# A bidirectional encoder block with expert-choice routing on 8 cores: the output projection is spread tile by tile between the next block's gates, and the copies of expert weights are moved out of the convolution

**Profiler page.** One profiled execution on the slowest core, in us unless ns is written; L12 is line 12 of the kernel. 1 busy time (PEld: TensorE's weight loads), 2 busy tenths in 40 slices (PEclk: granted clock), 3 DMA queues, 4 the chain that ended last, 5 costly groups with the idle time before them and its releaser, 6 DMA issues.

```text
span 2475.3 us, 26446 instructions; the slowest of 8 cores (2391.7 to 2475.3 us)
## 1 busy us (share of the span) xinstructions
PE 1692.7 (68%) x8552; PEld 788.6 (32%) x8552; DVE 1073.1 (43%) x1306; ACT 742.6 (30%) x1125; POOL 424.0 (17%) x569
## 2 busy tenths in 40 slices
PE   3682968776838887300049988989899995676764
PEld 2341433332424343200024434444344442222221
DVE  4632634446534443599942222222223221455555
ACT  2131523322324232243012121221222221556564
POOL 3221201111211000100011212211222121122221
PEclk8896988897969998655569989989999997878787
DMA  9959878796498777993017788777987856133331
GB/s 219 163 80 112 155 141 188 154 162 97 72 123 132 126 127 133 169 285 144 0 35 182 219 248 222 210 210 215 272 226 224 237 117 160 59 114 105 106 109 57
DMA packets 192181, 378.06 MB, mean 153 GB/s; under 512 B 27056, under 2 KB 99376, under 8 KB 192048
## 3 DMA queue, kind: packets, MB, share of 16 engines
q0 software_dynamic: 86880, 130.60, 35.9%
q1 hardware_dynamic: 105168, 245.78, 31.7%
HBM read 376.89 MB, written 142.61 MB: 210 GB/s over the span
## 4 chain that ended last, share of the span: by engine, by line
PE 37%; DMA 30%; DVE 18%; issue 7%; ACT 6%; POOL 1%; DVEq 0%; SPq 0%; ACTq 0%; POOLq 0%
DMA x_scr<-ye,idxT 12%; PE ps L572 12%; PE ps L772 5%; PE ps L778 5%; DMA v_scr<-vst 3%; DVE ti L1292 3%; DVE affT L1294 3%; DVE tv L1290 3%; PE ps L789 3%; PE ps L655 3%; DMA XA<-x 3%; PE ps L806 3%; DMA h_scr<-h2t 3%; DMA vS<-v_scr 3%; DMA XS<-x 2%
## 5 line engine op out<-in xcount | busy, mean ns | idle before, releaser
L772 PE MATMUL ps<-xgT,we 128*128 128x512 bf16 x1024 | 254.7, 394 | 34.1 <-ACT ye L1017 33.0
L572 PE MATMUL ps<-hT,Wgate 128*128 128x512 bf16 x1024 | 247.4, 399 | 3.7 <-ACT h2T L897 3.7
L778 PE MATMUL ps<-xgT,we 128*128 128x512 bf16 x1024 | 246.6, 384 | 0.0
L789 PE MATMUL ps<-we,hidT 128*128 128x512 bf16 x1024 | 228.5, 385 | 11.8 <-DVE hidT L1326 11.8
L536 POOL DMA_INDIRECT x_scr<-ye,idxT x64 | 102.5, 1602 | 629.1 <-DVE ye L1338 284.3
L1338 DVE TENSOR_SCALAR ye<-ps,tvT 128x512 f32<-128x512 f32 x64 | 48.1, 751 | 345.5 <-DMA x_scr<-ye,idxT 255.4
L806 PE MATMUL ps<-Wpg,h3T 128*128 128x512 bf16 x512 | 169.7, 491 | 38.2 <-DVE pT L1365 38.2
L1326 DVE TENSOR_TENSOR hidT<-ps,sge 128x512 bf16<-128x512 f32 x128 | 87.5, 689 | 235.6 <-PE ps L778 170.7
L739 PE MATMUL ps<-ident_f,tif 32*128 32x32 f32 x4 | 1.0, 394 | 235.4 <-DVE tif L1296 235.4
L772 PEld LDWEIGHTS ps<-xgT,we 128*128 128x128 bf16 x1024 | 101.7, 100 | 165.4 <-issue 53.3
L572 PEld LDWEIGHTS ps<-hT,Wgate 128*128 128x128 bf16 x1024 | 104.0, 102 | 136.5 <-issue 28.0
(11 more groups left out here) (148 smaller groups left out, 2436.1 us busy)
## 6 DMA issues: line engine op xcount, KB each, us to landing
we<-w SPq DMA_DIRECT2D x30, 2048.0 KB, 16.2
stg<-w_exp_gate SPq DMA_DIRECT2D x24, 1024.0 KB
stg<-w_exp_up SPq DMA_DIRECT2D x24, 1024.0 KB
stg<-w_exp_down SPq DMA_DIRECT2D x24, 1024.0 KB
w<-w_exp_gate POOLq DMA_DIRECT2D x20, 1024.0 KB, 26.0
w<-w_exp_up POOLq DMA_DIRECT2D x20, 1024.0 KB, 28.4
w<-w_exp_down POOLq DMA_DIRECT2D x20, 1024.0 KB, 29.7
XC<-x SPq DMA_DIRECT2D x32, 512.0 KB, 13.9
```

The costliest lines, as they stand in the source:

```text
L572: r = e.matmul(psf(bk), lhsT=W[:, k, c0:c0 + 128], rhs=hT[:, k, b * 512:(b + 1) * 512], start=(k == 0), stop=(k == 7))
L772: r = e.matmul(psf(bk), lhsT=Wg[:, k, fs], rhs=xgT[:, k, :], start=(k == 0), stop=(k == 7))
L778: r = e.matmul(psf(bk), lhsT=Wu_[:, k, fs], rhs=xgT[:, k, :], start=(k == 0), stop=(k == 7))
L789: r = e.matmul(psf(bk), lhsT=hidT[:, f, q * 128:(q + 1) * 128], rhs=Wd[:, f, h * 512:(h + 1) * 512], start=(f == 0), stop=(f == 7))
```

**Old kernel.**

| | before |
|---|---|
| time, median of 3 runs | 2489.96 us (2483.0 to 2601.09) |
| the profiled execution | 2477.01 us, span 2475.3 us (slowest core) |
| spans of the 8 cores | 2391.7 to 2475.3 us |
| TensorE matmuls busy | 1692.7 us, 68% |
| VectorE, ScalarE, GpSimd busy | 43%, 30%, 17% |
| the chain that ended last, by engine | PE 37%, DMA 30%, DVE 18%, issue 7%, ACT 6% |
| software queue (copies, gathers, scatters) | 130.60 MB, 35.9% of 16 engines' span |
| hardware queue (all other loads and stores) | 245.78 MB, 31.7% |

**Task.**

```python
h = rms_norm(x, norm1_g)                       # x: 2 sequences x 2048 tokens x 1024 per core
z = h @ w_in                                   # [glu_a | glu_b | pool_in | gate_conv | gate_pool]
gates = sigmoid(z[..., c3:] + b_gate)
y_conv = conformer_conv(glu_a, glu_b, ...)     # GLU, depthwise conv 31, LayerNorm, silu, 512 -> 1024
y_pool = multiscale_pool(pool_in, w_pool, pool_scale)
merged = gates[..., :D] * y_conv + gates[..., D:] * y_pool
x = x + merged @ w_out                         # the output projection
hn = rms_norm(x, norm2_g)
aff = softmax(hn @ w_router)                   # 16 experts
top_val, top_idx = top_k(aff.T, 256)           # per sequence, each expert picks 256 tokens
hid = silu(hn[top_idx] @ w_gate[e]) * (hn[top_idx] @ w_up[e])
x[top_idx] += (hid @ w_down[e]) * top_val
x = x + sigmoid(rms_norm(x, norm3_g) @ w_pg + b_pg) * rms_norm(p @ w_ple, ple_norm_g)
out = rms_norm(x, final_g)
```

**Patch.** Four things are changed. (1) `mgs` has two buffers, and tile i of block b is worked off after every second gate step of block b + 1; the last block's four tiles follow the last gates. To make room, `XC` has three buffers (four before) and `hb` two (four before), and the squares go to a buffer `junk`. (2) Copies are no longer issued in the convolution; one is issued per tile, except the last three of the first sequence, and what is left after the last tile in one go. A copy's last dimension is limited to 1024 instead of 2048. (3) Eight experts are copied instead of ten, and the expert loads wait for each copy by itself instead of all. (4) The loads of `Wgate` stand behind the first sequence's norms instead of between them; the second load of `Wu` stands behind the last tile instead of tile 11.

```diff
-COPIED = (2, 3, 5, 6, 8, 9, 11, 12, 14, 15)
+COPIED = (2, 4, 6, 8, 10, 12, 14, 15)
+def tiles3(n, q):
+    return sum(i % 16 % 3 == q for i in range(n))
...
-    hb = [rc.take("hb%d" % i, [128, D], BF16) for i in range(4)]
-    XC = [None, None] + [rc.take("XC%d" % i, [128, D], F32) for i in (2, 3)]
+    hb = [rc.take("hb%d" % i, [128, D], BF16) for i in range(2)]
+    XC = [None, None, rc.take("XC2", [128, D], F32)]
+    mgs = [None, rc.take("mg1", [128, 8, 512], BF16)]
...
 # SyncE
             for i in range(16):
                 t = 16 * s + i
-                if i >= 2 and i + 2 < 16:
-                    load_xc(i + 2)
-                if s + 1 < NSEQ and i + 4 < 16:
-                    load_next(i + 4)
-                e.wait_ge(C["x1a"], 2 * (t + 1))
-                e.dma_start(out=X1_ph[s, i], in_=XC[i % 4][:]).then_inc(C["x1st%d" % (i % 4)], 16)
+                if s + 1 < NSEQ and i + 2 < 16:
+                    load_next(i + 2)
                 if i >= 1:
                     store_h2(t - 1)
+                    if i + 2 < 16:
+                        load_xc(i + 2)
+                e.wait_ge(C["x1a"], 2 * (t + 1))
+                e.dma_start(out=X1_ph[s, i], in_=XC[i % 3][:]).then_inc(C["x1st%d" % (i % 3)], 16)
...
-        for j in range(4):
-            e.wait_ge(C["cv%d" % j], 16 * NCOPY // 4)
         for x_ in range(NE):
...
                 if x_ in COPIED:
+                    k = COPIED.index(x_)
+                    for c in (2 * (3 * k + m), 2 * (3 * k + m) + 1):
+                        e.wait_ge(C["cv%d" % (c % 4)], 16 * (c // 4 + 1))
...
 # GpSimd
-                e.dma_start(out=W16[m][k, r, :], in_=W32[m][COPIED[k], r, :], max_dma_last_dim=2048).then_inc(...)
+                e.dma_start(out=W16[m][k, r, :], in_=W32[m][COPIED[k], r, :], max_dma_last_dim=1024).then_inc(...)
...
-            if t % 4 == 3:
-                k = t // 4 * 2
-                src = w_in[k * 128:(k + 2) * 128, 1536:3584]...
-                e.dma_start(out=Wgate[:, k:k + 2, :], in_=src).then_inc(C["wgal"], 16)
+        for k in range(0, 8, 2):
+            src = w_in[k * 128:(k + 2) * 128, 1536:3584]...
+            e.dma_start(out=Wgate[:, k:k + 2, :], in_=src).then_inc(C["wgal"], 16)
...
-                copy_weights(2)      # per pair of convolution parts
...
-                copy_weights(1)      # per block of LayerNorm
...
                 root(stC, t, C["crs"])
-                if s + 1 < NSEQ and i + 4 < 16:
-                    root_x(16 * (s + 1) + i + 4)
-                copy_weights(1)
+                if s + 1 < NSEQ and i + 2 < 16:
+                    root_x(16 * (s + 1) + i + 2)
+                if s + 1 == NSEQ or i < 13:
+                    copy_weights(1)
                 if s + 1 < NSEQ and i == 11:
-                    e.wait_ge(C["hb"], 16 * (s + 2))
-                    load_wu()
                     e.wait_ge(C["yy"], 64 * (s + 1))
                     load_wglu()
+            if s + 1 < NSEQ:
+                e.wait_ge(C["hb"], 16 * (s + 2))
+                load_wu()
         copy_weights(NCOPY)          # unchanged: what is left; the first gather follows
...
 # TensorE
+        def tile_step(s, i):
+            t = 16 * s + i
+            if s + 1 < NSEQ:
+                turn_x(t + 16, hb[i % 2])
+            if i % 4 == 0:
+                e.wait_ge(C["mg"], 8 * (t // 4 + 1))
+            project(t)
+            if i >= 1:
+                turn_h2(t - 1)
+            if i >= 2:
+                route(t - 2)
...
                     branches(s, b, j)
-                if s + 1 < NSEQ:
-                    for tl in range(4):
-                        turn_x(16 * (s + 1) + 4 * b + tl, hb[tl])
-                for tl in range(4):
-                    t = 4 * B + tl
-                    ...
-                    project(t)
-                    if t % 16 >= 2:
-                        turn_h2(t - 2)
-                    if t % 16 >= 3:
-                        route(t - 3)
+                    if b > 0 and j % 2 == 1:
+                        tile_step(s, 4 * (b - 1) + j // 2)
+            for i in range(12, 16):
+                tile_step(s, i)
...
 # ScalarE
+        def tile_step(s, i):
+            t = 16 * s + i
+            e.wait_ge(C["x1a"], 2 * (t + 1))
+            ...
+            e.activation(out=junk[:], in_=XC[i % 3][:], func=AF.Square, accum_out=stC[:, 0, t:t + 1]).then_inc(C["csq"], 1)
+            if s + 1 < NSEQ and i + 2 < 16:
+                next_squares(s, i + 2)
+            if i >= 1:
+                h2_turned(t - 1)
...
 # VectorE
+        def tile_step(s, i):
+            t = 16 * s + i
+            if i >= 1:
+                h2_row(t - 1)
+            if s + 1 < NSEQ:
+                if i + 1 < 16:
+                    next_normed(s, i + 1)
+                x_turned(t + 16)
+            e.wait_ge(C["xc%d" % (i % 3)], 16 * tiles3(t + 1, i % 3))
+            for h in range(2):
+                ...                                  # wait for wo, XC += projection
+            if i >= 2:
+                logits(t - 2)
```

More of the change, by code:

```diff
@@ L185, in build @@
     rg = Bump(nc, base, R0 + 32 * K, 206 * K)
-    mgs = rg.take("mgs", [128, 8, 512], BF16)
+    mgs[0] = rg.take("mg0", [128, 8, 512], BF16)
     sgc = [rg.take("sgc%d" % i, [128, 512], F32) for i in range(2)]
@@ L190, in build @@
         XC[i] = rg.take("XC%d" % i, [128, D], F32)
+    junk = rg.take("junk", [128, D], BF16)
     rx = Bump(nc, base, R0 + 32 * K, 206 * K)
@@ L322, in load_xc @@
                 t = 16 * s + i
[L323 to L326, removed]
+                if i >= 3:
+                    e.wait_ge(C["x1st%d" % (i % 3)], 16 * (tiles3(16 * s + i, i % 3)))
+                    e.wait_ge(C["h2"], t - 2)
+                e.dma_start(out=XC[i % 3][:], in_=x_ph[s, i]).then_inc(C["xc%d" % (i % 3)], 16)
             def load_next(f):
@@ L346, in sync_prog @@
             load_xc(2)
-            load_xc(3)
-            if s + 1 < NSEQ:
-                load_next(2)
-                load_next(3)
             for i in range(16):
                 t = 16 * s + i
-                if i >= 2 and i + 2 < 16:
-                    load_xc(i + 2)
-                if s + 1 < NSEQ and i + 4 < 16:
-                    load_next(i + 4)
-                e.wait_ge(C["x1a"], 2 * (t + 1))
-                e.dma_start(out=X1_ph[s, i], in_=XC[i % 4][:]).then_inc(C["x1st%d" % (i % 4)], 16)
+                if s + 1 < NSEQ and i + 2 < 16:
+                    load_next(i + 2)
                 if i >= 1:
                     store_h2(t - 1)
+                    if i + 2 < 16:
+                        load_xc(i + 2)
+                e.wait_ge(C["x1a"], 2 * (t + 1))
+                e.dma_start(out=X1_ph[s, i], in_=XC[i % 3][:]).then_inc(C["x1st%d" % (i % 3)], 16)
             store_h2(16 * s + 15)
@@ L365, in sync_prog @@
         e.wait_ge(C["rt"], NTT)
-        for j in range(4):
-            e.wait_ge(C["x1st%d" % j], 128)
+        for j in range(3):
+            e.wait_ge(C["x1st%d" % j], 16 * tiles3(32, j))
         for j in range(2):
             e.wait_ge(C["h2st%d" % j], 256)
-        for j in range(4):
-            e.wait_ge(C["cv%d" % j], 16 * NCOPY // 4)
         for x_ in range(NE):
@@ L375, in sync_prog @@
                 if x_ in COPIED:
+                    k = COPIED.index(x_)
+                    for c in (2 * (3 * k + m), 2 * (3 * k + m) + 1):
+                        e.wait_ge(C["cv%d" % (c % 4)], 16 * (c // 4 + 1))
                     if x_ >= 2:
                         e.wait_ge(C[("hg", "hu", "dn")[m]], 8 * (x_ - 1))
-                    src = W16[m][COPIED.index(x_)].rearrange("(k p) f -> p k f", p=128)
+                    src = W16[m][k].rearrange("(k p) f -> p k f", p=128)
                     e.dma_start(out=WE[sl][m][:], in_=src).then_inc(C["we%d" % (3 * sl + m)], 16)
@@ L433, in copy_weights @@
                 r = slice(hh * 512, (hh + 1) * 512)
-                e.dma_start(out=W16[m][k, r, :], in_=W32[m][COPIED[k], r, :], max_dma_last_dim=2048).then_inc(C["cv%d" % (c % 4)], 16)
+                e.dma_start(out=W16[m][k, r, :], in_=W32[m][COPIED[k], r, :], max_dma_last_dim=1024).then_inc(C["cv%d" % (c % 4)], 16)
             copied[0] = min(copied[0] + n, NCOPY)
@@ L453, in gpsimd_prog @@
                 e.dma_start(out=Wsh[:], in_=wsh_d.rearrange("p (a r) -> p a r", r=16)).then_inc(C["wshl"], 16)
-            if t % 4 == 3:
-                k = t // 4 * 2
-                src = w_in[k * 128:(k + 2) * 128, 1536:3584].rearrange("(k p) c -> p k c", p=128)
-                e.dma_start(out=Wgate[:, k:k + 2, :], in_=src).then_inc(C["wgal"], 16)
+        for k in range(0, 8, 2):
+            src = w_in[k * 128:(k + 2) * 128, 1536:3584].rearrange("(k p) c -> p k c", p=128)
+            e.dma_start(out=Wgate[:, k:k + 2, :], in_=src).then_inc(C["wgal"], 16)
         e.dma_start(out=Wco[:], in_=w_co.rearrange("(k p) c -> p k c", p=128)).then_inc(C["wresl"], 16)
@@ L486, in gpsimd_prog @@
```

(110 more changed lines are left out.)

**Forecast.** TensorE was taken to set the pace in the gate stages, with a hole behind every block. Terms -40 -28 -38 -30 -8 +8 +55 +18 = -63, less overlap about -53 us, gave 2437 us, range 2360 to 2520.

**After the run.** Faster: a run takes 1.2% less time than it did.

The changed kernel took 2457.96 us (median of 4 runs, 2450.36 to 2467.65) against 2489.64 us before: a ratio of 0.9884, 95% interval 0.9836 to 0.9931. So it is 1.2% faster. The prediction was 2437 us. Executions that fell in a second, slower state, which any kernel shows now and then, are left out of every ratio (among them one of the four of before, 2601.09 us, two of the ten of the spreading alone and one of the two of the last experiment, 2712.12 us), so a ratio is not quite the quotient of the medians.

The account below looks back on a forecast made before the run.

Parts of the forecast that it names:

- a discount for overlap: Whole kernel: the summed -63 us shrinks to about -53 us for some overlap with a fuller DMA.
- The copies out of the convolution: Convolutions: without copies, TensorE's 41.7 us wait for vS falls to about 10; 38 us gained, 30 in the second sequence.
- the later `Wgate`: Start of the kernel: loading `Wgate` later gains perhaps 8 us.
- The holes between the blocks: Gate stages: next block's gates fill the holes of three blocks in four; 40 us off the first sequence, 28 the second.
- the late `Wu`: Gate stages: `Wu`, now loaded last, costs 8 us.
- The burst in front of the first gather: Before the first gather: 19 copies in its queue, about 15 fitting the top-k stretch, make it 55 us late.
- Half pieces: Software queue: a copy of about 10 us costs 10 to 13 us with half pieces.
- The slower end that was named: Small pieces cost nearly in proportion to their number: 15 us and more a copy, gather 150 us late, 2540 us.
- Two more experts cast: Experts: two more loaded in f32 and cast on ScalarE, which waits for staging loads; about 8 us each, 18 in all.

Follow-up runs that it names:

- the spreading alone: The changed kernel with copies as before (ten experts, pieces of 2048, issued in the convolution and in all tiles): 2499.31 us, ratio 1.0002.
- the last experiment: The kernel before with eight copied experts, pieces of 1024, late `Wgate`, no copies in the convolution or first sequence's tiles: 2583.29 us (profiled execution).

**Why the prediction came near, and which of its steps failed.**

**Main cause.** The gain comes from the part of the change that concerns the copies of expert weights, above all from taking them out of the convolution; the spreading of the tiles, with the later load of `Wu` that comes with it, brought nothing. The kernel before with the copies' part alone (no copies in the convolution, eight experts, half pieces, late `Wgate`) took 0.9862 of the time before (0.9817 to 0.9907), the whole change 0.9884 (0.9836 to 0.9931), the tiles spread with the copies as before 1.0002 (0.9966 to 1.0038). In the changed kernel the way to the first gate is 42.7 us shorter and the second convolution 33.4; the burst of copies in front of the first gather and the experts take 44.8 and 37.8 us back.

That the predicted 2437 us lay near the measured 2457.96 is in part luck. The prediction's terms sum to -63 us (-53 after a discount for overlap); the stages of the two profiled executions sum to +1, because the gates' stages fell short of the forecast by 34 and 21 us and the experts cost 20 more, while the burst cost 10 less. The measured gain of 32 us comes, as far as these executions show, from two things that the prediction does not have: the profiled execution of before, from which it was worked out, was 21 us quicker in the mean of its cores than 14 others, and the slowest core, whose time counts, lies 19.9 us above the mean of the cores instead of 35.0. That the cores lie closer together comes with the spreading too: with the tiles spread and the copies as before the mean of the cores was 14.2 us longer and the slowest 19.7 above it, so the two cancel. With the copies' part alone the mean was 24.8 us shorter and the slowest 25.0 above it. Why the cores lie closer was not tested.

**The copies out of the convolution: right.** The prediction took 38 us and 8 more (for the later `Wgate`) off the way to the first gate and 30 off the second convolution. In the mean of the cores it was 42.7 (230.7 to 188.0) and 33.4 (163.2 to 129.8). TensorE's wait of 41.7 us for vS disappeared; with the tiles spread and copies in the convolution, both stages were as long as before (236.0 and 165.4 us). That kernel has the later `Wgate` as well and reached its first gate no earlier than before, so no run shows the 8 us.

**The holes between the blocks: wrong, and the largest miss.** The step said that TensorE's waits behind a block, 59.6 us, are filled by the next block's gates, 40 us in the first sequence and 28 in the second, and that `Wu`, now loaded last, costs 8. Measured were +2.4 and -7.0 us for the two stages. Two things were overlooked. First, the waits come with the copies' load more than with the program's order: in the order of before, taking 13 copies out of these tiles shortened the first sequence's stretch from 288.0 to 262.7 us and the waits for h2T from 39.4 to 18.4 us. Without these copies the spreading brings them down to 3.1 us; with them, only to 36.3. In the second sequence, which has no `Wu` to wait for, the stage took 291.0 us spread and 290.3 in the old order: TensorE waited 44.6 us for VectorE's h2 rows in place of 26.1 for h2T and 11.3 for `mgs`.

Second, the late `Wu` was mis-sized: not 8 us but 21.6 in the mean of the cores (17.3 to 27.2), 13.4 without copies in the tiles, 51.1 with the copies as before; in the old order TensorE never waited for it. `Wu` lies in the memory of the input tiles (`XA`), so its load waits until the next sequence's last input tile is normed, and with two normed tiles held ahead (`hb`) instead of four that comes later. In the first sequence these two explain the whole difference between the orders: 21.6 us more for `Wu` and 3.1 less for h2T are 18.5, and the stretch took 306.5 us spread against 288.0. A spreading with `Wu` loaded in time was not tested. By these waits, an estimate, it would win some 3 us in the changed kernel, 16 without copies in the tiles and 24 with the copies as before. Issuing a tile's store in front of the next load, the other remedy that the trace suggested, made the stores in a row vanish and the stretch no shorter (314.7 against 306.0 us on cores 4 to 7).

**The burst in front of the first gather: right in size.** The prediction said 55 us; the gathered rows came 55.8 us after the indices, against 11.0 before, so 45 us more. That it is the burst is shown by making it longer: 13 more copies in it cost 144.8 us, 11.1 each, with the spreading, and 143.3 us without. At that price 45 us are about four of the 19 copies, so some 15 found room in the top-k stretch, as the prediction had it.

**Half pieces: right within its bounds.** The prediction put a copy of 10 us at 10 to 13 with half pieces. In the burst it was 11.1, and the pieces themselves make 0.9 us a copy (849 against 892 us of the software queue for 48 copies); pieces of the old size shortened the way to the gathered rows by 7.4 us. The slower end that was named (15 us and more a copy) was far off. The Trainium skill, "DMA: Bandwidth & Descriptors", section "Specifications", puts the least transfer at full rate at 512 B. The half pieces here write 512 B, as the packet counts show (49,152 packets more for 48 copies of 1 MB), from 1 KB of f32; that no large price was found agrees with it.

**Two more experts cast: too small, and by another wait.** 18 us were forecast, for casts on ScalarE that wait for the staged weights; the stage grew by 37.8 (822.9 to 860.7), and by 24.1 with the copies' part alone. The kernels with ten copied experts took 823 to 824 us for it, those with eight 847 to 869, whatever the order of their tiles. ScalarE's idle time in front of the casts rose from 167.9 to 305.6 us, all of it waiting for the staged weights, but TensorE has no wait for a cast weight here. It waits for the gathers of the later experts, before on core 0 (1270.5:2101.5) and in the changed kernel on core 2 (1216.2:2082.6):

```profile
PE ps L755 <- DMA xg<-h_scr,idxT: 22.7, 3, 8.9
...
PE ps L761 <- DMA xg<-h_scr,idxT: 52.7, 10, 9.7
```

In the mean of the cores it is 20.5 and 51.5 us, 31.0 of the 37.8; with the copies' part alone 53.1, with ten experts copied and the tiles spread 26.6. On cores 4 to 7 a gather took 5.8 to 6.5 us to land before and 9.6 to 11.4 in the changed kernel (medians). That the added f32 loads slow them is likely and not shown.

**What stays open.** Which stage makes the executions of one kernel differ, and why the cores of the changed kernel lie closer together, was not followed. Of the copies' part, the number of experts and the later `Wgate` were never changed by themselves.

**What to carry to other kernels.**

Before filling a hole in one engine, find out whether that engine's order makes it: look at the DMA share in the stretch, and try the stretch once without its background transfers. Look also at what the new order delays: here one weight load, moved behind the last tile, cost more than the filled holes brought. Background copies have a price wherever they stand, and it differs by place: here a copy cost 1.9 to 3.6 us in the first sequence's tiles (25.3 and 46.3 us for 13) and 11 us in the burst in front of a gather that shares its queue. When a wait in the chain is for a transfer and the DMA share is at 1, a better order of issue may only move the wait to the next transfer, as it did here. And where the slowest of several cores counts, compare the mean of the cores as well: here one half of the change made the mean longer and brought the cores closer together.

**What the runs showed of the hardware.**

A burst of copies can stop GpSimd itself. With 32 copies left (no copies in the first sequence's tiles, tiles spread), the chain of core 5 has, between groups of four:

```profile
892.91 4.04 POOL w L438 x4
896.95 84.64 issue
981.59 4.03 POOL w L438 x4
985.62 68.39 issue
1054.02 4.04 POOL w L438 x4
```

Issuing one copy takes about 1 us, and then GpSimd stands still for 84.64 and 68.39 us, later for 31 to 55, and waits for nothing that the profile shows. It looks like a queue that takes no more; that was not tested by itself. It fits that in the kernel with pieces of 2048, where a copy has half as many packets, GpSimd issues twelve copies in a row and then stands still once, for 171 and 175 us on the two cores read. TensorE turned the indices of the first gather at 1113 us, the last copy was issued at 1284.9 us and the gather at 1286.2 us; its rows were there 29 us later. So here the gather starts late because GpSimd itself is held up. With 19 copies left it is the queue instead: with pieces of 2048 GpSimd had issued the last copy at 1079 us (core 4), stood waiting for the indices for 73 us and issued the gather at once, and the rows still came 50 us after the indices.
